# Forgetting attention: cumulated gates as two more columns of queries and keys

## The chip, the cores and the metric

The kernel runs on one core of a Trainium2 chip. The metric is the device time of one execution in microseconds; for the kernel before, three runs are given by their median, and one more was profiled. Each core has a tensor engine (TensorE, in the profile PE, with PEld for its weight loads), a vector engine (VectorE, DVE), a scalar engine (ScalarE, ACT), GpSimd (POOL) and a queue that issues transfers (SyncE, SP). They run their own instruction streams and wait for each other by semaphores.

## The reference

256 tokens of width 1024 pass through three blocks in float32: a state-space and attention block with two layers, a block with convolution, attention and a mixture of experts, and a third block with two attentions side by side. Only the second attention of the third block changes, the forgetting attention ("fox"): eight heads of 64 columns, a causal mask, and a bias that is the difference of cumulated log gates of query and key.

```python
def fox_attention(q, k, v, log_f):
    seq = q.shape[1]
    scale = 1.0 / math.sqrt(HEAD_DIM_B)
    cum = jnp.swapaxes(jnp.cumsum(log_f, axis=1), 1, 2)
    outs = []
    for i in range(seq // Q_BLOCK):
        lo, hi = i * Q_BLOCK, (i + 1) * Q_BLOCK
        s = jnp.einsum('bqhd,bkhd->bhqk', q[:, lo:hi], k[:, :hi],
                       preferred_element_type=jnp.float32) * scale
        s = s + (cum[:, :, lo:hi, None] - cum[:, :, None, :hi])
        qp = lo + jnp.arange(Q_BLOCK)
        kp = jnp.arange(hi)
        s = jnp.where(kp[None, :] <= qp[:, None], s, -jnp.inf)
        p = jax.nn.softmax(s, axis=-1).astype(v.dtype)
        outs.append(jnp.einsum('bhqk,bkhd->bqhd', p, v[:, :hi]))
    return jnp.concatenate(outs, axis=1)
```

Its inputs are `qb` and `kb`, the normalised products of the tokens with two parts of `w_in`, and `log_f`, the log-sigmoid of eight gate columns. The other attention of the block ("mla", latent attention) has products of 96 columns per head and a mask by chunks. Both results are gated, multiplied with a branch matrix each, merged by two sigmoid gates and multiplied with `w_out`.

## The kernel before, in words

Activations stay in SBUF as 256 tokens in two tiles of 128 partitions or, turned, as columns of 256 tokens. Weights stream from memory into a ring of six slots. PSUM has eight banks of 512 float32 columns, given out in turn (`fresh`, L651): a product waits until what lay in its bank before has been copied out.

Blocks 1 and 2 are not touched. In block 3 (`last_block` on each engine) the work is cut into generators: `proj` (40 steps of weight products), `foxprep` (norm, gates and turns of fox's queries and keys), `mlaprep` (the same for latent attention), `fox` and `mla` (the attentions, 34 steps each). `last_order` (L165) writes the order in which every engine takes their steps, in 40 turns: in a turn first a step of `proj` (on VectorE last), one of `foxprep`, from turn 7 on two of `fox`, from turn 23 on two of `mla`, then one or two of `mlaprep`. No engine leaves this order: an instruction that waits holds all behind it.

Fox goes over four blocks: two query tiles times two groups of four heads. A block's eight steps stand in four turns: scores in the first, the transposes of the probabilities in the last. With the first query tile a head has 128 keys, with the second 256. On TensorE a head is (`fox_scores`, L1421): a product of 64-row slices of `qbT` and `kbT`, and beside it, in the same bank, the negated cumulated gate of the keys as a product of the negated log gates, spread over 128 columns, with a triangle (`tri`):

```python
                te.matmul(ps[:, 0:nk], L3.qbT[64 * half:64 * half + 64, hd // 2, qb * 128:qb * 128 + 128],
                          L3.kbT[64 * half:64 * half + 64, hd // 2, 0:nk], start=True, stop=True)
                m = te.matmul(ps[:, 256:384], bc(L3.nlf[:, hd:hd + 1], 128), tri[:, :], start=True, stop=True)
```

and for the second query tile two more, with the triangle and with ones (L1428, L1429). VectorE's `fox_scores` (L3062) then adds the query's cumulated gate and the mask and scales the product: two operations per head with 128 keys, three with 256. Latent attention has one product per head (`mla_scores`, L1415), and one or two operations on VectorE (L3054).

The turns ahead of it (`fox_prep`, L1331): the cumulation of the gates (three small products, L1336 to L1338), then 16 transposes of 128 columns, two heads each, into four banks. ScalarE and VectorE copy two banks each (`out_copy`). `mla_prep` (L1349) turns five slices of the latent vectors, then multiplies them with `uq` and `ukv`, and eleven steps later turns queries and keys per head (96 columns). All transposes stand at L664, nearly all weight products at L676, the output product at L1471. VectorE's `mla_prep` (L2972) normalises the latent vectors (L2980, L2981) and later the queries and keys (L2999 to L3044).

Of the kernel before, what the change touches and what calls it, by code (L numbers as in the profile page):

```python
# [7 lines left out]
ALU = mybir.AluOpType  # L8
# [156 lines left out]
def last_order(proj_last=False):  # L165

    out, n = [], dict(proj=0, foxprep=0, mlaprep=0, fox=0, mla=0)
    total = dict(proj=40, foxprep=7, mlaprep=25, fox=34, mla=34)
# [47 lines left out]
def program(nc, x, w_in, conv_w, conv_b, dt_bias, a_log, d_skip, ssm_norm_w, sinks, w_out, ln_g, ln_b,  # L216
# [6 lines left out]
    with ctx:  # L223
# [174 lines left out]
        class L3:  # L398
# [17 lines left out]
            qbT = ar(21312, 4, 256)  # L416
            kbT = ar(22336, 4, 256)
            msk = ar(23360, 2, 128)
# [5 lines left out]
            ksq = [ar(12352 + 1280 * tt, 512) for tt in range(2)]  # L424
# [222 lines left out]
        def tensor_program(te):  # L647
# [683 lines left out]
            def fox_prep():  # L1331
# [155 lines left out]
        def scalar_program(se):  # L1487
# [377 lines left out]
            def last_proj():  # L1865
# [20 lines left out]
            def fox_prep():  # L1886
# [7 lines left out]
                yield  # L1894
                for o, dst in ((0, L3.qbT), (512, L3.kbT)):
                    out_copy(("qkT", o, 0), dst[:, 0:2, :], bank("qkT", o, 0)[:, :].rearrange("p (a n) -> p a n", a=2))
                    yield

            def mla_prep():
# [23 lines left out]
                ready(*[("ev", n, i, k) for n in ("qa", "kva") for i in range(2) for k in range(2)])  # L1923
# [38 lines left out]
            def last_block():  # L1962
# [9 lines left out]
                for tt in range(2):  # L1972
                    out_copy(("qb", tt), L3.qkb[:, tt, 0:512], bank("qb", tt)[:, :])
                in_order(last_order(), dict(
                    proj=last_proj(), foxprep=fox_prep(), mlaprep=mla_prep(), fox=last_attention("fox", L3.scB, L3.pTB, 1.0),
# [10 lines left out]
        def vector_program(ve):  # L1986
# [947 lines left out]
            def fox_prep():  # L2934
# [11 lines left out]
                for tt in range(2):  # L2946
# [4 lines left out]
                    for k, o in ((0, L3.C_QB), (8, L3.C_KB)):  # L2951
                        ve.tensor_tensor(q3[:, k:k + 8, :], q3[:, k:k + 8, :], rows(prm[:, o:o + 64], 8), ALU.mult
# [9 lines left out]
                ve.tensor_tensor(lf, lf, nlf, ALU.subtract).then_inc(*v.step())  # L2962
                behind()
                ve.tensor_scalar(nlf, lf, -1.0, None, ALU.mult).then_inc(*v.done("lf"))
                yield
                v.wait_ge(*at.of("mm", "cum"))
                ve.tensor_copy(L3.cum, bank("cum")[:, 0:16]).then_inc(*v.done("ev", "cum"))
                for o, dst in ((0, L3.qbT), (512, L3.kbT)):
                    out_copy(("qkT", o, 1), dst[:, 2:4, :], bank("qkT", o, 1)[:, :].rearrange("p (a n) -> p a n", a=2))
# [84 lines left out]
            def mla_scores(sc, k, qb, hd, nk):  # L3054
                ps, dst, i = bank("sc", "mla", k, hd % 4), sc[:, hd % 4, :], hd % 4
                ready(("mm", "sc", "mla", k, i), ("masks",))
                if qb:
                    ve.tensor_copy(dst[:, 0:128], ps[:, 0:128]).then_inc(*v.step())
                ve.tensor_tensor(dst[:, nk - 128:nk], ps[:, nk - 128:nk], L3.msk[:, 0, :], ALU.add
                                 ).then_inc(*v.done("ev", "sc", "mla", k, i))  # L3060

            def fox_scores(sc, k, qb, hd, nk):  # L3062
                ps, dst, i = bank("sc", "fox", k, hd % 4), sc[:, hd % 4, :], hd % 4
                ready(("mm", "sc", "fox", k, i), ("masks",), ("ev", "cum"))
                cq = L3.cum[:, 8 * qb + hd:8 * qb + hd + 1]
                if qb:
                    ve.tensor_scalar(dst[:, 0:128], ps[:, 256:384], cq, None, ALU.add).then_inc(*v.step())
                ve.scalar_tensor_tensor(dst[:, nk - 128:nk], ps[:, 128 + nk:256 + nk], cq, L3.msk[:, 1, :],
                                        ALU.add, ALU.add).then_inc(*v.step())
                behind()  # L3070
# [298 lines left out]
```

## Time and profile before

| | us |
|---|---|
| median of 3 runs | 1951.5 (1950.1 to 1953.34) |
| profiled execution | 1948.61 |
| its span | 1946.9 |
| TensorE busy in the span | 1583.3 (81%) |
| VectorE busy | 690.6 (35%) |
| ScalarE busy | 302.3 (16%) |

The span runs from the first to the last instruction of the profiled execution; 1.7 us of that execution lie around it. Times below are us from the start of the span. A busy share is an average over stages with different limits, so a change in one stage is read in that stage: block 3 is the part from about 1677 us on.

### The profile page before, as it was taken

The numbers are of one execution on the slowest core, as the hardware profiler recorded it, in microseconds if no ns is written. First come the engines' busy times: TensorE is split into PE (matmuls) and PEld (weight loads), VectorE is DVE, ScalarE is ACT, GpSimd is POOL, SyncE is SP. The second block draws the span as 40 slices with busy tenths as digits, with TensorE's granted clock in tenths as the row PEclk, the third lists the DMA queues.
The fourth block names the chain that finished last, engine by engine and source line by source line (L and its number), as shares of the span: only waits on it lengthen the run. The fifth ranks groups of instructions, "written<-read, shape, count | busy, mean of one in ns | idle before, by whom it ended". The sixth has DMA issues, their size and how long they took to land.

```text
span 1946.9 us, 22318 instructions
## 1 busy us (share of the span) xinstructions
PE 1583.3 (81%) x9722; PEld 963.2 (49%) x9722; DVE 690.6 (35%) x1451; ACT 302.3 (16%) x804; POOL 12.6 (1%) x37
## 2 busy tenths in 40 slices
PE   9999999999999999775655665655656465999999
PEld 7675567755699995222221222212222112457886
DVE  2673455634486864212110111111111101145533
ACT  0243313433122102000000000000000000223220
POOL 0000000000000000000000000000000000000000
PEclk9999999999999999988787888778888778999999
DMA  9751276414243456999999999999999999944200
GB/s 377 270 147 52 88 290 217 130 44 165 102 163 141 174 217 263 428 432 432 430 430 431 430 430 432 430 427 431 425 423 430 433 430 428 341 151 176 97 32 22
DMA packets 87787, 554.48 MB, mean 285 GB/s; under 512 B 4512, under 2 KB 11424, under 8 KB 74112
## 3 DMA queue, kind: packets, MB, share of 16 engines
q1 hardware_dynamic: 86544, 548.81, 70.1%
q0 software_dynamic: 1136, 4.10, 0.6%
q8 instruction: 84, 1.38, 0.3%
q14 instruction: 23, 0.19, 0.0%
HBM read 551.85 MB, written 1.05 MB: 284 GB/s over the span
## 4 chain that ended last, share of the span: by engine, by line
PE 59%; DMA 35%; DVE 4%; ACT 1%; issue 0%; SPq 0%; POOL 0%; DVEq 0%; ACTq 0%; POOLq 0%
PE bank L676 27%; DMA ring<-in_w 22%; DMA arena<-in_w 13%; PE bank L1153 8%; PE bank L703 6%; PE bank L685 6%; PE bank L1181 3%; PE bank L664 2%; PE bank L1471 1%; PE bank L874 1%; PE bank L808 1%; PE bank L788 1%; DMA prm<-in_pk 1%; DVE arena L2123 0%; PE bank L1424 0%
## 5 line engine op out<-in xcount | busy, mean ns | idle before, releaser
L1153 PE MATMUL bank<-ring,arena 128*32 128x512 f32 x1216 | 285.6, 729 | 153.7 <-DMA arena<-in_w 101.0
L676 PE MATMUL bank<-arena,ring 128*128 128x128 f32 (+1 forms) x2528 | 393.6, 315 | 0.5 <-DVE arena L3081 0.5
L676 PEld LDWEIGHTS bank<-arena,ring 128*128 128x128 f32 x2528 | 357.1, 191 | 28.0 <-issue 4.3
L1153 PE MATMUL bank<-arena 128*32 128x512 f32 x832 | 228.4, 720 | 104.7 <-DMA ring<-in_w 104.7
L1153 PEld LDWEIGHTS bank<-ring,arena 128*32 128x32 f32 x1216 | 71.3, 131 | 276.3 <-issue 276.3
L676 PE MATMUL bank<-ring,arena 128*128 128x512 f32 (+3 forms) x520 | 205.2, 544 | 1.7 <-DVE ring L2418 0.8
L1153 PEld LDWEIGHTS bank<-arena 128*32 128x32 f32 x832 | 55.8, 129 | 189.2 <-issue 189.0
L1181 PE MATMUL bank<-ring,arena 128*32 128x512 f32 x576 | 118.0, 645 | 25.7 <-DMA arena<-in_w 17.1
L676 PEld LDWEIGHTS bank<-ring,arena 128*128 128x128 f32 x520 | 96.1, 190 | 84.1 <-issue 72.3
L703 PE MATMUL bank<-ring,arena 128*128 128x512 f32 (+1 forms) x320 | 129.2, 561 | 2.2 <-DMA ring<-in_w_vd 1.0
L685 PE MATMUL bank<-arena,ring 128*64 128x256 f32 x1024 | 112.7, 380 | 0.0
L1181 PE MATMUL bank<-arena 128*32 128x512 f32 x384 | 95.3, 653 | 16.8 <-DMA ring<-in_w 16.8
L2780 DVE TENSOR_TENSOR arena<-arena,bank 128x512 f32<-128x512 f32 x16 | 11.0, 687 | 270.7 <-PE bank L1153 270.7
L2777 DVE SCALAR_TENSOR_TENSOR arena<-arena,tmp 128x512 f32<-128x512 f32 x16 | 11.1, 692 | 244.1 <-ACT arena L1809 244.1
L1124 PE MATMUL bank<-arena 128*128 128x128 f32 x512 | 73.1, 310 | 30.0 <-DVE arena L2759 28.6
L703 PEld LDWEIGHTS bank<-ring,arena 128*128 128x128 f32 x320 | 61.1, 194 | 65.4 <-issue 56.9
L1124 PEld LDWEIGHTS bank<-arena 128*128 128x128 f32 x512 | 69.8, 223 | 45.2 <-DVE arena L2759 41.3
L685 PEld LDWEIGHTS bank<-arena,ring 128*64 128x64 f32 x1024 | 72.7, 137 | 37.3 <-issue 1.3
L1812 ACT COPY arena<-bank 128x512 f32<-128x512 f32 x16 | 9.4, 586 | 389.5 <-PE bank L1167 389.5
L1195 PE MATMUL bank<-arena 128*128 128x512 f32 x120 | 57.9, 615 | 13.5 <-DVE arena L2789 13.5
L2789 DVE COPY arena<-bank 128x512 f32<-128x512 f32 x15 | 10.4, 692 | 161.1 <-PE bank L1181 161.1
L1181 PEld LDWEIGHTS bank<-ring,arena 128*32 128x32 f32 x576 | 32.2, 118 | 67.1 <-issue 63.0
(403 smaller groups left out, 1513.9 us busy)
## 6 DMA issues: line engine op xcount, KB each, us to landing
ring<-in_w SPq DMA_DIRECT2D x53, 4096.0 KB, 31.6
arena<-in_w SPq DMA_DIRECT2D x35, 4096.0 KB, 38.0
ring<-in_w_in SPq DMA_DIRECT2D x40, 2048.0 KB, 8.2
ring<-in_w_mod SPq DMA_DIRECT2D x6, 2048.0 KB, 12.4
ring<-in_w_out SPq DMA_DIRECT2D x6, 2048.0 KB, 7.9
arena<-in_w SPq DMA_DIRECT2D x6, 2048.0 KB, 10.5
ring<-in_w SPq DMA_DIRECT2D x6, 2048.0 KB, 12.1
ring<-in_w_out SPq DMA_DIRECT2D x16, 512.0 KB, 9.0
```

The source lines that it names most:

```text
L664: i = te.transpose(ps[0:m, o:o + k], src, ident[0:k, 0:k])
L676: i = te.matmul(ps, lhsT, rhs, start=n0 + k == 0, stop=n0 + k == n - 1)
L685: i = te.matmul(ps[64 * a:64 * a + 64, 0:256], wv[:, c, col[a]:col[a] + 64], srcT[:, c, :], start=c == 0, stop=c == kc - 1)
L703: i = te.matmul(ps, srcT[:, c, 128 * tt:128 * tt + 128], wv[:, c, o:o + n], start=n0 + k == 0, stop=n0 + k == total - 1)
L788: i = te.matmul(pss[a][:, 256 * gi:256 * gi + nk], L1.qT[64 * a:64 * a + 64, 4 * kp + 2 * g2 + gi, qb * 128:qb * 128 + 128], L1.kT[64 * a: ...
L808: i = te.matmul(ps[64 * a:64 * a + 64, 0:128], L1.vt[:, j if qb else 0, 64 * kv:64 * kv + 64], L1.pT[:, g % 2, nk * a + 128 * j:nk * a + 1 ...
L874: m = te.matmul(ps[:, 64 * i:64 * i + 64], L1.Mt[:, i, :], L1.xdt[:, tt, 64 * hd:64 * hd + 64], start=True, stop=True)
L1124: m = te.matmul(P[4 + j][:, 128 * i:128 * i + 128], LM.u[:, tt, 128 * c:128 * c + 128], LM.Ss[:, f, 128 * tt:128 * tt + 128], start=tt == ...
L1153: m = te.matmul(ps[32 * j:32 * j + 32, :], LM.xg[:, f, 128 * k + 32 * j:128 * k + 32 * j + 32], vs[j][:, 512 * (k % 2):512 * (k % 2) + 512 ...
L1181: m = te.matmul(pss[n][32 * j:32 * j + 32, :], LM.hT[:, 128 * k + 32 * j:128 * k + 32 * j + 32], vs[j][:, 512 * n:512 * n + 512], start=k ...
L1195: te.matmul(ps[:, :], LM.SwT[:, 128 * tt:128 * tt + 128], LM.yy[:, 512 * n:512 * n + 512], start=True, stop=True).then_inc(*t.done("mm", * ...
L1471: m = te.matmul(ps[:, 0:n], L3.mga[:, c, 128 * tt:128 * tt + 128], weights(("wo3", g))[:, c, o:o + n], start=c == 0, stop=c == 7)
```

## The change

The bias is taken into the product. The normalised queries and keys of a head go into rows of 66 columns (`qf`, `kf`) in place of 64: the query's 65th column is 1 and its 66th is 8 times its cumulated gate, the key's 65th is -8 times its cumulated gate and its 66th is 1. A product over 66 rows then gives 8 times the biased score, and the factor 0.125 moves into the exponential. The cumulation on TensorE stays. Each head is now turned by itself: 32 transposes of 66 columns into eight banks, after VectorE has written the cumulated columns ("forget"), a step later than before (`foxprep` has eight steps, `fox` starts in turn 8). `masked` adds a mask 256 wide in one VectorE operation per head, for both attentions. The mask now lies in the router's weight tile; the new tiles take room of the branch gates, whose writers (ScalarE) and the squares of latent attention get waits for the transposes and for fox's last scores.

```diff
@@ last_order @@
-    total = dict(proj=40, foxprep=7, mlaprep=25, fox=34, mla=34)
+    total = dict(proj=40, foxprep=8, mlaprep=25, fox=34, mla=34)
...
-        add("fox", 0 if turn < 7 else 2)
+        add("fox", 0 if turn < 8 else 2)
@@ class L3 @@
-            qbT = ar(21312, 4, 256)
-            kbT = ar(22336, 4, 256)
-            msk = ar(23360, 2, 128)
+            qf, kf = (ar(o, 1056).rearrange("p (t h n) -> p t h n", t=2, n=66) for o in (11584, 23360))
+            qbT = ar(13632, 8, 256)
+            kbT = ar(21312, 8, 256)
+            msk = wr[:, :, :].rearrange("p a b -> p (a b)")[:, 0:512].rearrange("p (a b) -> p a b", b=256)
...
-            ksq = [ar(12352 + 1280 * tt, 512) for tt in range(2)]
+            ksq = [ar(12352, 512), ar(3584, 512)]
@@ TensorE, fox_prep @@
-                ready(("qkb",))
-                for o in (0, 512):
-                    for j in range(2):
-                        turn(("qkT", o, j), [(256 * i + 128 * tt, L3.qkb[:, tt, o + 128 * (2 * j + i):
-                                                                      o + 128 * (2 * j + i) + 128])
+                yield
+                ready(("qkb",), ("forget",), ("masks",))
+                for o, src in ((0, L3.qf), (512, L3.kf)):
+                    for j in range(4):
+                        turn(("qkT", o, j), [(256 * i + 128 * tt, src[:, tt, 2 * j + i, :])
                                              for i in range(2) for tt in range(2)])
@@ TensorE, fox_scores @@
-                ps, half = fresh("sc", "fox", k, hd % 4), hd % 2
-                ready(*[("ev", "qkT", o, j) for o in (0, 512) for j in range(2)], ("lf",))
-                te.matmul(ps[:, 0:nk], L3.qbT[64 * half:64 * half + 64, hd // 2, qb * 128:qb * 128 + 128],
-                          L3.kbT[64 * half:64 * half + 64, hd // 2, 0:nk], start=True, stop=True)
-                m = te.matmul(ps[:, 256:384], bc(L3.nlf[:, hd:hd + 1], 128), tri[:, :], start=True, stop=True)
-                if qb:
-                    te.matmul(ps[:, 384:512], bc(L3.nlf[:, 8 + hd:9 + hd], 128), tri[:, :], start=True, stop=False)
-                    m = te.matmul(ps[:, 384:512], bc(L3.nlf[:, hd:hd + 1], 128), ones[:, :], start=False, stop=True)
-                m.then_inc(*t.done("mm", "sc", "fox", k, hd % 4))
+                ps = fresh("sc", "fox", k, hd % 4)
+                ready(*[("ev", "qkT", o, j) for o in (0, 512) for j in range(4)])
+                te.matmul(ps[:, 0:nk], L3.qbT[0:66, hd, qb * 128:qb * 128 + 128], L3.kbT[0:66, hd, 0:nk],
+                          start=True, stop=True).then_inc(*t.done("mm", "sc", "fox", k, hd % 4))
@@ ScalarE, last_proj, fox_prep and mla_prep @@
-                        a.wait_ge(*at.of("mm", name, i))
+                        ready(("mm", name, i), ("qkb", "read") if name == "mga" else ("mm", "sc", "fox", 3, 3))
...
-                    out_copy(("qkT", o, 0), dst[:, 0:2, :], bank("qkT", o, 0)[:, :].rearrange("p (a n) -> p a n", a=2))
+                    for j in (0, 2):
+                        out_copy(("qkT", o, j), dst[0:66, 2 * j:2 * j + 2, :],
+                                 bank("qkT", o, j)[0:66, :].rearrange("p (a n) -> p a n", a=2))
...
-                ready(*[("ev", n, i, k) for n in ("qa", "kva") for i in range(2) for k in range(2)])
+                ready(*[("ev", n, i, k) for n in ("qa", "kva") for i in range(2) for k in range(2)], ("qkb", "read"))
@@ VectorE, fox_prep; its copies of banks 1 and 3 change like ScalarE's @@
-                        ve.tensor_tensor(q3[:, k:k + 8, :], q3[:, k:k + 8, :], rows(prm[:, o:o + 64], 8), ALU.mult
+                        ve.tensor_tensor(to[:, tt, :, 0:64], q3[:, k:k + 8, :], rows(prm[:, o:o + 64], 8), ALU.mult
...
-                ve.tensor_scalar(nlf, lf, -1.0, None, ALU.mult).then_inc(*v.done("lf"))
...
-                ve.tensor_copy(L3.cum, bank("cum")[:, 0:16]).then_inc(*v.done("ev", "cum"))
+                ready(("mm", "cum"), ("masks",))
+                cum = bank("cum")[:, 0:16].rearrange("p (t h b) -> p t h b", t=2, b=1)
+                ve.tensor_scalar(L3.qf[:, :, :, 65:66], cum, 8.0, None, ALU.mult).then_inc(*v.step())
+                ve.tensor_scalar(L3.kf[:, :, :, 64:65], cum, -8.0, None, ALU.mult).then_inc(*v.done("forget"))
@@ VectorE, in place of mla_scores and fox_scores @@
+            def masked(kind, sc, k, qb, hd, nk):
+                i = hd % 4
+                ready(("mm", "sc", kind, k, i), ("masks",))
+                ve.tensor_tensor(sc[:, i, 0:nk], bank("sc", kind, k, i)[:, 0:nk],
+                                 L3.msk[:, 0 if kind == "mla" else 1, 256 - nk:256], ALU.add
+                                 ).then_inc(*v.done("ev", "sc", kind, k, i))
@@ GpSimd; the two affine selects move to the wider mask's second half @@
+            ge.memset(L3.qf[:, :, :, 64:65], 1.0).then_inc(*p.step())
+            ge.memset(L3.kf[:, :, :, 65:66], 1.0).then_inc(*p.step())
```

The first place where TensorE's order matters is the preparation: from the cumulation (on `tri`) to the scores of fox's first block. Before (transposes stand on `ident`, 128x512 is the values' product, 128x384 the latent queries, 128x256 the branch gates):

```order
L1336 MATMUL bank<-sm,tri 128x8
...
L664 MATMUL bank<-ident,arena 128x128 x18
L676 MATMUL bank<-ring,arena 128x512 x4
L664 MATMUL bank<-ident,arena 128x128 x8
L676 MATMUL bank<-ring,arena 128x384 x6
L676 MATMUL bank<-ring,arena 128x512 x4
L1424 MATMUL bank<-arena 128x128
L1426 MATMUL bank<-tri,sm 128x128
...
L676 MATMUL bank<-ring,arena 128x384 x6
L676 MATMUL bank<-arena,ring 128x256 x8
```

And now (the later file's lines; 66x128 are fox's transposes):

```order
L1337 MATMUL bank<-sm,tri 128x8
...
L665 MATMUL bank<-ident,arena 128x128 x10
L677 MATMUL bank<-ring,arena 128x512 x4
L665 MATMUL bank<-ident,arena 66x128 x16
L677 MATMUL bank<-ring,arena 128x384 x6
L677 MATMUL bank<-ring,arena 128x512 x4
L665 MATMUL bank<-ident,arena 66x128 x16
L677 MATMUL bank<-ring,arena 128x384 x6
L677 MATMUL bank<-arena,ring 128x256 x8
L1425 MATMUL bank<-arena 128x128 x4
```

The ten latent turns, which stood behind eight query transposes (18 in one row), follow the cumulation at once; fox's transposes moved behind the first and the second half of a values' product, and the first scores behind a branch gate's product.

The second place is around fox's fourth block and the turns of the latent queries and keys (96x128). Before:

```order
L1390 MATMUL bank<-arena 64x128 x4
L1424 MATMUL bank<-arena 128x256
L1426 MATMUL bank<-tri,sm 128x128
L1428 MATMUL bank<-tri,sm 128x128
L1429 MATMUL bank<-ones,sm 128x128
...
L664 MATMUL bank<-ident,arena 96x128 x8
L676 MATMUL bank<-arena,ring 128x256 x8
L664 MATMUL bank<-ident,arena 96x128 x8
```

And now:

```order
L665 MATMUL bank<-ident,arena 128x128 x4
L665 MATMUL bank<-ident,arena 96x128 x8
L677 MATMUL bank<-arena,ring 128x256 x8
L1391 MATMUL bank<-arena 64x128 x4
L1425 MATMUL bank<-arena 128x256 x4
L665 MATMUL bank<-ident,arena 96x128 x8
```

The first turns of the latent queries now stand ahead of the fourth block's scores, where they stood behind them.

## Rows read from the trace of the kernel before

**Rows 1.** The page's 40 slices: TensorE's granted clock in tenths of full speed

```profile
PEclk9999999999999999988787888778888778999999
```

**Rows 2.** Stretches in us, their length, busy us (instructions) by engine, clock, DMA

```profile
core 0: us, PE busy (x) PEld busy (x) DVE busy (x) ACT busy (x) POOL busy (x), PEclk, DMA share, GB/s
1000.00:1400.00 400.00, 239.94 (x1606) 95.17 (x1610) 60.60 (x125) 16.62 (x33) 0.00 (x0) 0.82 1.00 429
1677.00:1947.00 270.00, 264.02 (x1182) 187.11 (x1182) 114.80 (x304) 56.10 (x162) 1.83 (x4) 1.00 0.32 115
1780.00:1810.00 30.00, 30.00 (x154) 23.91 (x153) 24.21 (x70) 9.05 (x27) 0.00 (x0) 1.00 0.57 211
```

**Rows 3.** The chain that ended last, in block 3: start us, us, engine

```profile
1738.94 1.30 DVE arena L2014 x2
...
1916.20 27.52 PE bank L1471 x80
```

**Rows 4.** The timeline of PE, first block's scores: start us, us, instructions

```profile
1752.27 0.49 PE L1424 MATMUL bank<-arena 64*128 64x128 f32 x2
1752.68 0.49 PE L1426 MATMUL bank<-tri,sm 128*128 128x128 f32 x2
...
1755.51 4.04 PE L676 MATMUL bank<-ring,arena 128*128 128x384 f32 x12
```

**Rows 5.** The timeline of PE, third block's scores

```profile
1799.44 0.70 PE L1424 MATMUL bank<-arena 64*128 64x256 f32 x2
1800.06 0.49 PE L1426 MATMUL bank<-tri,sm 128*128 128x128 f32 x2
1800.39 0.39 PE L1428 MATMUL bank<-tri,sm 128*128 128x128 f32 x2
1800.61 0.39 PE L1429 MATMUL bank<-ones,sm 128*128 128x128 f32 x2
...
1805.31 10.53 PE L676 MATMUL bank<-arena,ring 128*128 128x256 f32 x48
```

**Rows 6.** The timeline of PE, latent attention's scores, first and third block

```profile
1847.11 1.16 PE L1418 MATMUL bank<-arena 96*128 96x128 f32 x8
1848.10 10.53 PE L676 MATMUL bank<-arena,ring 128*128 128x256 f32 x48
...
1879.05 1.99 PE L1418 MATMUL bank<-arena 96*128 96x256 f32 x8
1880.88 5.34 PE L676 MATMUL bank<-arena,ring 128*128 128x256 f32 x24
```

**Rows 7.** The timeline of PE, turns of the latent queries

```profile
1827.06 1.04 PE L664 MATMUL bank<-ident,arena 128*96 128x128 f32 x8
1827.94 3.62 PE L676 MATMUL bank<-arena,ring 128*128 128x256 f32 x16
```

**Rows 8.** The timeline of PE, cumulation, query transposes and latent turns

```profile
1737.25 0.28 PE L1336 MATMUL bank<-sm,tri 128*128 128x8 f32 x2
...
1737.83 2.02 PE L664 MATMUL bank<-ident,arena 128*128 128x128 f32 x16
1740.29 0.44 PE L664 MATMUL bank<-ident,arena 128*128 128x128 f32 x2 [0.43 <-DVE arena L2014]
1740.56 3.60 PE L676 MATMUL bank<-ring,arena 128*128 128x512 f32 x8
```

**Rows 9.** The timeline of DVE, end of gates, latent vectors, latent queries and keys

```profile
1736.49 0.17 DVE L2964 TENSOR_SCALAR sm<-sm 128x16 f32<-128x16 f32 x1
...
1738.36 0.35 DVE L2981 TENSOR_SCALAR arena<-arena,sm 128x256 f32<-128x256 f32 x1
...
1801.04 0.35 DVE L3067 TENSOR_SCALAR arena<-bank,sm 128x128 f32<-128x128 f32 x1 [1.19 <-PE bank L1429]
...
1815.96 0.29 DVE L3044 COPY arena<-arena 128x256 f32<-128x256 f32 x1
```

**Rows 10.** The timeline of ACT, copy of the values' second half

```profile
1752.38 0.58 ACT L1520 COPY arena<-bank 128x512 f32<-128x512 f32 x1 [4.89 <-PE bank L676]
```

More of the change, by code:

```diff
@@ L1894, in fox_prep @@
                 yield
+                yield
                 for o, dst in ((0, L3.qbT), (512, L3.kbT)):
-                    out_copy(("qkT", o, 0), dst[:, 0:2, :], bank("qkT", o, 0)[:, :].rearrange("p (a n) -> p a n", a=2))
+                    for j in (0, 2):
+                        out_copy(("qkT", o, j), dst[0:66, 2 * j:2 * j + 2, :],
+                                 bank("qkT", o, j)[0:66, :].rearrange("p (a n) -> p a n", a=2))
                     yield
@@ L1974, in last_block @@
                 in_order(last_order(), dict(
-                    proj=last_proj(), foxprep=fox_prep(), mlaprep=mla_prep(), fox=last_attention("fox", L3.scB, L3.pTB, 1.0),
+                    proj=last_proj(), foxprep=fox_prep(), mlaprep=mla_prep(), fox=last_attention("fox", L3.scB, L3.pTB, 0.125),
                     mla=last_attention("mla", L3.scA, L3.pTA, 1.0 / math.sqrt(96.0))))
@@ L2950, in fox_prep @@
                     behind()
-                    for k, o in ((0, L3.C_QB), (8, L3.C_KB)):
-                        ve.tensor_tensor(q3[:, k:k + 8, :], q3[:, k:k + 8, :], rows(prm[:, o:o + 64], 8), ALU.mult
+                    for k, o, to in ((0, L3.C_QB, L3.qf), (8, L3.C_KB, L3.kf)):
+                        ve.tensor_tensor(to[:, tt, :, 0:64], q3[:, k:k + 8, :], rows(prm[:, o:o + 64], 8), ALU.mult
                                          ).then_inc(*v.step())
@@ L2961, in fox_prep @@
                 behind()
-                ve.tensor_tensor(lf, lf, nlf, ALU.subtract).then_inc(*v.step())
-                behind()
-                ve.tensor_scalar(nlf, lf, -1.0, None, ALU.mult).then_inc(*v.done("lf"))
+                ve.tensor_tensor(lf, lf, nlf, ALU.subtract).then_inc(*v.done("lf"))
                 yield
-                v.wait_ge(*at.of("mm", "cum"))
-                ve.tensor_copy(L3.cum, bank("cum")[:, 0:16]).then_inc(*v.done("ev", "cum"))
+                ready(("mm", "cum"), ("masks",))
+                cum = bank("cum")[:, 0:16].rearrange("p (t h b) -> p t h b", t=2, b=1)
+                ve.tensor_scalar(L3.qf[:, :, :, 65:66], cum, 8.0, None, ALU.mult).then_inc(*v.step())
+                ve.tensor_scalar(L3.kf[:, :, :, 64:65], cum, -8.0, None, ALU.mult).then_inc(*v.done("forget"))
+                v.also("ev", "cum")
+                yield
                 for o, dst in ((0, L3.qbT), (512, L3.kbT)):
-                    out_copy(("qkT", o, 1), dst[:, 2:4, :], bank("qkT", o, 1)[:, :].rearrange("p (a n) -> p a n", a=2))
+                    for j in (1, 3):
+                        out_copy(("qkT", o, j), dst[0:66, 2 * j:2 * j + 2, :],
+                                 bank("qkT", o, j)[0:66, :].rearrange("p (a n) -> p a n", a=2))
                     yield
@@ L3052, in mla_prep, with last_attention @@
                             yield
[L3054 to L3070, printed above, removed]
-                ve.scalar_tensor_tensor(dst[:, 0:nk], ps[:, 0:nk], 0.125, dst[:, 0:nk], ALU.mult, ALU.add
-                                        ).then_inc(*v.done("ev", "sc", "fox", k, i))
-            def last_attention(kind, sc, pT, scores, scl, gT, gname, free):
+            def masked(kind, sc, k, qb, hd, nk):
[4 more added lines that the diff above has]
+                                 ).then_inc(*v.done("ev", "sc", kind, k, i))
+            def last_attention(kind, sc, pT, scl, gT, gname, free):
                 mx, sume = L3.small[kind]
@@ L3086, in last_attention @@
                     for i in range(4):
-                        scores(sc, k, qb, 4 * hb + i, nk)
+                        masked(kind, sc, k, qb, 4 * hb + i, nk)
                         if i == 1:
@@ L3139, in last_block @@
                     proj=last_proj(), foxprep=fox_prep(), mlaprep=mla_prep(),
-                    fox=last_attention("fox", L3.scB, L3.pTB, fox_scores, 1.0, L3.gbT, "gb3", ("qkb", "read")),
-                    mla=last_attention("mla", L3.scA, L3.pTA, mla_scores, 1.0 / math.sqrt(96.0), L3.gaT, "ga3",
+                    fox=last_attention("fox", L3.scB, L3.pTB, 0.125, L3.gbT, "gb3", ("qkb", "read")),
+                    mla=last_attention("mla", L3.scA, L3.pTA, 1.0 / math.sqrt(96.0), L3.gaT, "ga3",
                                        ("mm", "kaT", 3))))
@@ L3233, in gpsimd_program @@
             ge.memset(L3.msk[:, :, :], 0.0).then_inc(*p.step())
+            ge.memset(L3.qf[:, :, :, 64:65], 1.0).then_inc(*p.step())
+            ge.memset(L3.kf[:, :, :, 65:66], 1.0).then_inc(*p.step())
             p.wait_ge(*p.last())
-            ge.affine_select(out=L3.msk[:, 0, 64:128], in_=L3.msk[:, 0, 64:128], compare_op=ALU.is_ge, fill=NEG,
+            ge.affine_select(out=L3.msk[:, 0, 192:256], in_=L3.msk[:, 0, 192:256], compare_op=ALU.is_ge, fill=NEG,
                              base=-64, pattern=[[0, 64]], channel_multiplier=1).then_inc(*p.step())
             p.wait_ge(*p.last())
-            ge.affine_select(out=L3.msk[:, 1, :], in_=L3.msk[:, 1, :], compare_op=ALU.is_ge, fill=NEG,
+            ge.affine_select(out=L3.msk[:, 1, 128:256], in_=L3.msk[:, 1, 128:256], compare_op=ALU.is_ge, fill=NEG,
                              base=0, pattern=[[-1, 128]], channel_multiplier=1).then_inc(*p.done("masks"))
```

## The prediction

> **What bounds the kernel now.** I read the page's slices first: the reader is to see that TensorE's granted clock reads 9 in the last six, after a long stage of 7 and 8 [rows 1]. Blocks 1 and 2 end at about 1677 us, in the 35th slice; the change lies in block 3, behind it. The table of stretches puts numbers on it: from 1677 to 1947 us TensorE is busy 264.0 of 270.0 us at a granted clock of 1.00 (2.4 GHz), while VectorE works 114.8 us, ScalarE 56.1 us, and the DMA engines are used to 0.32 [rows 2]. In the expert stage the same table shows the other picture: 239.9 of 400 us and a DMA share of 1.00 [rows 2]. So in block 3 time is TensorE time. The chain that ended last says the same: in this block it is TensorE rows from end to end, broken once by 1.30 us of VectorE at 1738.94 us, and its last link is the 27.52 us of the output product [rows 3]. What is taken off TensorE's stream here shortens the kernel by that much, as long as no other engine becomes late.
>
> How the timeline is read: a busy time includes the tail of a pipelined product, so I price a piece by the distance from its start to the start of what follows. One float32 product leaves two rows, one transpose one row.
>
> **What is removed from TensorE.** Each of the four blocks of forgetting attention multiplies four heads. In the first block a head is a product with 64 rows (1752.27 to 1752.68: 0.41 us) and one with the triangle; the four heads take 1752.27 to 1755.51, 3.24 us [rows 4]. The second block repeats this. In the third a head has a 64-row product with 256 columns (0.62 us) and three with triangle and ones (0.33, 0.22 and 0.32 us), and four heads take 1799.44 to 1805.31, 5.87 us [rows 5]; the fourth repeats that. Together 2 x 3.24 + 2 x 5.87 = 18.2 us.
>
> **What takes its place.** One product per head with 66 rows. The nearest rows are latent attention's 96-row products, of the same columns and in the same surroundings: four with 128 columns take 1847.11 to 1848.10, 0.99 us, four with 256 take 1879.05 to 1880.88, 1.83 us [rows 6]. That gives 2 x 0.99 + 2 x 1.83 = 5.6 us. The rows between which 66 lies differ: at the 64-row price (0.41 and 0.62 us each) the four blocks would be 2 x 4 x 0.41 + 2 x 4 x 0.62 = 8.2 us. I take the 96-row price, because the dear part of the old pieces sits at the change between row counts: the first triangle product behind a 64-row one takes 0.33 us, the next, of the same size, 0.22 us [rows 5]. A stream of 66-row products among 128-row ones is more like latent attention. The other end, 2.6 us more, stays for the range.
>
> The Trainium skill, TensorEngine Tiling (Array Packing), Key Properties, speaks against the change here: two tiles of 64 rows can work at once, which 66 rows forgo. By that rule the 64-row products of two heads would share their time, only half of their 8.2 us would be saved, and the gain would be smaller by 4.1 us. The trace doesn't bear it out: between any two 64-row products stands a product with the triangle, and each keeps its full 0.41 or 0.62 us [rows 4, 5]. The same section says that a change of tiling mode drains the engine, which the 0.33 against 0.22 us agrees with [rows 5].
>
> **What is added.** Turning per head takes 32 transposes instead of 16. Eight transposes with 96 columns take 1827.06 to 1827.94, 0.88 us [rows 7], so the 16 more cost 1.75 us.
>
> **The order around the preparation.** Before, eight query transposes stood between the cumulation and the turns of the latent vectors, and hid the VectorE work that those need. Now the latent turns follow the cumulation at once. The cumulation's three products start at 1737.25 and the next row at 1737.83 [rows 8]; the normalised latent vectors are there when VectorE's last product of 1738.36 + 0.35 us is done [rows 9], some 0.2 us earlier without the negation, a row of 0.17 us, and its wait [rows 9]. TensorE would wait from 1737.9 to about 1738.55: 0.65 us. In return the old wait of 0.43 us at 1740.29 for VectorE's copies [rows 8] goes, since no latent turn needs a bank that has just been filled. What is late next: the first key transposes take bank 4 and then bank 5, which holds the second half of the values' product, finished just ahead of them. ScalarE's copy of it starts 0.11 us behind its end and takes 0.58 us [rows 10]; 0.44 us of transposes covers part, and I set 0.35 us, with about 0.1 us for the signal. The other banks were emptied at least a product of 3.4 us earlier.
>
> **Edits that I cost at nothing.** The two cumulated columns are written by two small VectorE operations in place of a copy and a negation, while TensorE has 3.4 us of values' product (from 1740.56 in the trace of before) ahead of the query transposes [rows 8]. The four more copies out of banks, and ScalarE's 0.58 us each [rows 10], lie beside the products that follow; the first scores come a whole turn later than before, behind two projections. The masking takes one VectorE operation per head instead of up to three, which only shortens work beside TensorE. GpSimd fills its two columns and the wider mask right at the start of block 3, over 50 us ahead of their use. The waits of ScalarE's branch gates on the transposes and on the last scores are for work that the order puts several turns earlier. If this cover went, each of these would cost its own length, well under 1 us.
>
> **The sum.** -18.2 + 5.6 + 1.75 + 0.65 + 0.35 - 0.43 = -10.2 us (unrounded). The profiled execution took 1948.6 us (span 1946.9, 1.7 around it), 2.9 under the median of 1951.5. It would become 1938.4 us, and a median **1941.3 us**.
>
> **Rivals.** *New waits eat part of the gain.* TensorE reached the turns of latent queries at 1827.06 [rows 7]. The fourth block's scores now stand behind them, so all of the old 18.2 us are gone ahead of them, and three new blocks (3.8 us), the transposes (1.75) and the waits (0.57) have come: 12.1 us earlier, at about 1815.0. VectorE's normalisation, which they need, ended at 1815.96 + 0.29 = 1816.25 [rows 9], and VectorE was busy 24.2 of 30 us before that [rows 2]. If it doesn't move, TensorE waits 1.3 us. For it: that density. Against it: VectorE's own work stood behind its wait of 1.19 us for the third block's scores [rows 9], of which it now does less. With the 64-row price on top (2.6 us) the gain is 10.2 - 1.3 - 2.6 = 6.3 us: 1945.2 us.
>
> *The change doesn't pay.* The time comes off TensorE, but the weights are late at a later product and the gain shrinks below what can be measured. About 0.2%, 3.9 us, is what a measurement of this kernel can tell from no change. More than 6 us of new waiting would be needed; with a DMA share of 0.32 [rows 2] little speaks for it. About 1949 us.
>
> *Slower: the granted clock falls.* From the cumulation to the first scores TensorE now has 42 transposes, 4.6 us at the price above, in three bursts, two of them with a wait. If it were granted 1.2 GHz there, some 21 us of stream would take 42. From 14.1 us of stream at half clock on, it decides (10.2 + 3.9). Then the time is 1951.5 - 10.2 + 21 = 1962 us. For it: in the expert stage, where TensorE has been idle for long, the mean granted clock is 0.82 [rows 2]. Against it: 18 transposes at 1737.83 to 1740.7 with a wait among them [rows 8] left the clock of block 3 at 1.00 [rows 2]. The Trainium skill, TensorE: Matmul & The Clock Gate, Part 4, holds that transposes don't count as busy for the clock; the rows just named don't show that here.
>
> **Chances and range.** Forecast 0.80, new waits 0.12, doesn't pay 0.04, slower 0.04. So faster by over 0.2% has 0.92, within 0.2% 0.04, slower 0.04. The best case has no new wait (-11.2 us: 1940.3) and, with the 1.4 us by which the lowest run of before lies under the median and a little for rounding, reaches 1938.0; the other end takes in the case of new waits, with as little on top: 1946.0.
>
> **What would show it.** Right: the four blocks' scores at about 1.0, 1.0, 1.8 and 1.8 us from first to next start; eight transposes of 66 columns in 0.88 us; TensorE's wait at the latent turns near 0.65 us and at the key transposes near 0.35 us, no other above 0.5 us up to the output; the output product starting near 1906 instead of 1916 us; a clock of 1.00 throughout. Wrong: scores at 1.6 and 2.5 us (the 64-row price), a wait ahead of the latent queries' turns (VectorE became late), a longer output product or one that waits for weights, or a granted clock under 1.00 between 1737 and 1760 us.

## The result, and the profile after

| | before | after |
|---|---|---|
| median of 4 runs (us) | 1950.8 (1949.81 to 1953.34) | 1938.7 (1936.52 to 1939.45) |
| ratio | | 0.9944, 95% interval 0.9932 to 0.9955 |
| profiled execution, span (us) | 1948.61, 1946.9 | 1939.45, 1937.6 |

The change saves 12.1 us by the medians (8.8 to 13.3 us by the interval). The forecast was 1941.3 us; the measured time lies inside its range and 2.6 us under it. A profiled pair alone is too rough for a gain of this size: block 3's cumulation begins 1.42 us later in the profile of after, and what TensorE does ahead of it is not part of the change (over the profiles of this document it begins at 1733.67 to 1737.25 us in kernels with the old scores and at 1734.13 to 1738.77 us in those with the new). So every reading below uses one **stretch** of TensorE, from the start of the first cumulation product to the start of the first output product. Before it is 178.79 us (1737.25 [rows 8] to 1916.04 us), after 168.10 us (1738.67 to 1906.77 us, first and last row of the second fence below): 10.69 us less, where the sum said 10.2. The other 1.4 us of the 12.1 do not stand in this stretch, and the interval takes in 10.69 us. The last row of the stretch before, in TensorE's timeline, is:

```profile
1916.04 27.67 PE L1471 MATMUL bank<-ring,arena 128*128 128x512 f32 x80
```

In the timeline of TensorE (start us, us, instructions; in brackets the idle time and what ended it) these rows of after answer to [rows 4 to 8]:

```profile
1738.67 0.28 PE L1337 MATMUL bank<-sm,tri 128*128 128x8 f32 x2
...
1739.97 1.31 PE L665 MATMUL bank<-ident,arena 128*128 128x128 f32 x10 [0.57 <-DVE arena L2984]
1741.12 3.60 PE L677 MATMUL bank<-ring,arena 128*128 128x512 f32 x8
1744.56 1.91 PE L665 MATMUL bank<-ident,arena 128*66 128x128 f32 x16
1746.30 7.47 PE L677 MATMUL bank<-ring,arena 128*128 128x384 f32 x20
...
1753.61 0.60 PE L665 MATMUL bank<-ident,arena 128*66 128x128 f32 x4
1754.45 1.50 PE L665 MATMUL bank<-ident,arena 128*66 128x128 f32 x12 [0.24 <-ACT arena L1516]
1755.79 4.04 PE L677 MATMUL bank<-ring,arena 128*128 128x384 f32 x12
...
1763.11 1.06 PE L1425 MATMUL bank<-arena 66*128 66x128 f32 x8
1764.01 3.60 PE L677 MATMUL bank<-ring,arena 128*128 128x512 f32 x8
...
1801.82 1.99 PE L1425 MATMUL bank<-arena 66*128 66x256 f32 x8
1803.65 10.53 PE L677 MATMUL bank<-arena,ring 128*128 128x256 f32 x48
...
1814.91 1.53 PE L665 MATMUL bank<-ident,arena 128*128 128x128 f32 x12
...
1871.74 5.34 PE L677 MATMUL bank<-arena,ring 128*128 128x256 f32 x24
1876.93 0.66 PE L665 MATMUL bank<-ident,arena 128*128 128x128 f32 x4
...
1892.88 14.05 PE L677 MATMUL bank<-arena,ring 128*128 128x256 f32 x64 [0.49 <-DVE arena L3071]
1906.77 27.67 PE L1467 MATMUL bank<-ring,arena 128*128 128x512 f32 x80
```

The reader is to see three things. The first block's scores take 0.90 us (1763.11 to 1764.01) instead of 3.24, the third 1.83 (1801.82 to 1803.65) instead of 5.87; with the second (0.99) and fourth (1.83) that is 5.55 us in place of 18.21, or -12.66. Turning queries per head takes 16 transposes in 1.74 us (1744.56 to 1746.30), where eight stood. And the waits with a bracket are the only ones that the timeline marks for TensorE in this stretch: 0.57 us for the latent vectors, 0.24 us for ScalarE's copy, and 0.49 us late in latent attention, where before had 0.48 us.

The ledger of the stretch: scores -12.66, sixteen more transposes +1.75, the two new waits +0.81, the old wait of 0.43 us [rows 8] gone; together -10.5 us, and 0.16 us left. Most of that stands in latent attention, where transposes follow 24 rows of products: after 5.19 us now (1871.74 to 1876.93, and the same in the next block), after 5.26 (1880.88 [rows 6] to 1886.14) and 5.25 us before, 0.13 us in all. The table of stretches of after answers to [rows 2]; its clock column stays at 1.00:

```profile
1677.00:1938.00 261.00, 254.23 (x1145) 181.96 (x1143) 108.10 (x275) 58.34 (x166) 2.24 (x6) 1.00 0.34 122
1735.00:1760.00 25.00, 24.19 (x99) 14.50 (x98) 8.34 (x30) 7.20 (x15) 0.00 (x0) 1.00 0.37 135
```

### The profile page after: what moved, and what is told of

The parts are those of the page before. It is cut to its first block, busy times and chain, and to the rows that moved or that the text cites. A ratio compares the mean times of both kernels' runs of the same rounds, so it can differ in the third digit from the quotient of the medians.

```text
span 1937.6 us, 22198 instructions
## 1 busy us (share of the span) xinstructions
PE 1576.1 (81%) x9674; PEld 958.1 (49%) x9674; DVE 683.6 (35%) x1421; ACT 303.4 (16%) x806; POOL 13.0 (1%) x39
## 4 chain that ended last, share of the span: by engine, by line
PE 59%; DMA 35%; DVE 4%; ACT 1%; issue 1%; SPq 0%; POOL 0%; DVEq 0%; ACTq 0%; POOLq 0%
PE bank L677 26%; DMA ring<-in_w 22%; DMA arena<-in_w 12%; PE bank L1154 8%; PE bank L704 6%; PE bank L686 6%; PE bank L1182 3%; PE bank L665 3%; PE bank L1467 1%; PE bank L875 1%; PE bank L809 1%; PE bank L789 1%; DMA prm<-in_pk 1%; DVE arena L2122 0%; DVE arena L2402 0%
## 5 line engine op out<-in xcount | busy, mean ns | idle before, releaser
L1154 PE MATMUL bank<-ring,arena 128*32 128x512 f32 x1216 | 289.1, 732 | 152.0 <-DMA arena<-in_w 100.7
L1154 PE MATMUL bank<-arena 128*32 128x512 f32 x832 | 234.1, 734 | 100.2 <-DMA ring<-in_w 100.2
L1182 PE MATMUL bank<-ring,arena 128*32 128x512 f32 x576 | 119.3, 660 | 25.2 <-DMA arena<-in_w 13.9
L1182 PE MATMUL bank<-arena 128*32 128x512 f32 x384 | 93.9, 646 | 18.5 <-DMA ring<-in_w 18.5
## 6 DMA issues: line engine op xcount, KB each, us to landing
arena<-in_w SPq DMA_DIRECT2D x6, 2048.0 KB, 10.7
```

Source lines behind the costliest of these rows:

```text
L1154: m = te.matmul(ps[32 * j:32 * j + 32, :], LM.xg[:, f, 128 * k + 32 * j:128 * k + 32 * j + 32], vs[j][:, 512 * (k % 2):512 * (k % 2) + 512 ...
L1182: m = te.matmul(pss[n][32 * j:32 * j + 32, :], LM.hT[:, 128 * k + 32 * j:128 * k + 32 * j + 32], vs[j][:, 512 * n:512 * n + 512], start=k ...
```

## The experiments

**My theory**: TensorE's stream is what ends block 3, so the gain is what left the stream, and the dear part of it was the change between 64 and 128 rows. **Rivals**: the new order of the turns or VectorE's lighter masks bring part of it; 64-row products of two heads work side by side, and the change gives that up; transposes pull the clock down. Each run was compared with the kernel before on its own chip (medians 1948.81 us for the order alone, masks heavier, no triangle and 64 rows; 1947.21 for kinds together, scores twice and transposes twice; 1948.3 for masks in the shapes of before).

**The order alone.** The kernel before, with the turns after the cumulation one step later, as in the change:

```diff
-    total = dict(proj=40, foxprep=7, mlaprep=25, fox=34, mla=34)
+    total = dict(proj=40, foxprep=8, mlaprep=25, fox=34, mla=34)
...
-        add("fox", 0 if turn < 7 else 2)
+        add("fox", 0 if turn < 8 else 2)
```

(with a `yield` behind the cumulation on three engines.)

> The kernel before, with the new order alone: the transposes of queries and keys a step later, forgetting attention from turn 8 on, all products and VectorE operations as before. Same stretch of the profile (before 178.8). Theory: TensorE's work is the same; the latent turns wait some 0.6 us for VectorE, the old wait of 0.43 us goes: 178.5 to 179.3, no difference in time that can be measured. Rival (the order frees the gain): under 175.

Measured: 1947.36 us, ratio 0.9997 (0.9987 to 1.0006); stretch 179.01 us, scores 18.21 us as before. In TensorE's timeline:

```profile
1734.04 0.37 PE L1338 MATMUL bank<-sm,ones 128*128 128x8 f32 x2
1735.18 1.31 PE L664 MATMUL bank<-ident,arena 128*128 128x128 f32 x10 [0.78 <-DVE arena L2984]
```

The order alone saves no time: it trades the old wait of 0.43 us for one of 0.78 us. That wait is 0.57 us in the change, which has no negation in VectorE's stream; the prediction had put the negation at some 0.2 us.

**Masks heavier.** The changed kernel, with VectorE's masks done over again:

```diff
+                for _ in range((2 if qb else 1) if kind == "fox" else 1 if qb else 0):
+                    ve.tensor_tensor(sc[:, i, 0:nk], bank("sc", kind, k, i)[:, 0:nk],
+                                     L3.msk[:, 0 if kind == "mla" else 1, 256 - nk:256], ALU.add).then_inc(*v.step())
+                    behind()
```

> The changed kernel, with VectorE's masking again in as many operations per head as before (three or two for forgetting attention, two for latent attention with 256 keys), the extra ones being repeats. Measured in the profile from the first product of the cumulation to the first of the output product: 178.8 us before, 168.1 us in the changed kernel. Theory (only TensorE's stream counts): 168.1, within 0.4; the time within 0.1% of the changed kernel's. Rival (VectorE's relief is part of the gain): 170 or more.

Measured: 1940.43 us, ratio 0.9957 (0.994 to 0.9974); stretch 171.58 us. The scores take 5.55 us as in the change. That is outside what the theory allowed (168.1, within 0.4). The 3.5 us more are waits, most of them in latent attention's last blocks:

```profile
1811.54 0.66 PE L665 MATMUL bank<-ident,arena 128*128 128x128 f32 x4 [0.20 <-DVE arena L3096]
...
1876.05 0.66 PE L665 MATMUL bank<-ident,arena 128*128 128x128 f32 x4 [1.37 <-DVE arena L3096]
1885.73 1.99 PE L677 MATMUL bank<-arena,ring 128*128 128x256 f32 x8 [0.38 <-DVE arena L2913]
1888.45 0.66 PE L665 MATMUL bank<-ident,arena 128*128 128x128 f32 x4 [0.73 <-DVE arena L3096]
```

But this run is heavier than the kernel before: in latent attention it does two operations of 256 columns (0.42 us each), where before did two of 128 (0.29 us each). So it shows that VectorE's cover is thin, not that the lighter masks were part of the gain. The next run settles that.

**Masks in the shapes of before.** The changed kernel, with the masks of both attentions cut as in the kernel before (an extract):

```diff
-                ve.tensor_tensor(sc[:, i, 0:nk], bank("sc", kind, k, i)[:, 0:nk],
...
+                if qb:
+                    ve.tensor_scalar(dst[:, 0:128], ps[:, 0:128], 0.0, None, ALU.add).then_inc(*v.step())
+                ve.scalar_tensor_tensor(dst[:, nk - 128:nk], ps[:, nk - 128:nk], 0.0, m[:, 128:256],
+                                        ALU.add, ALU.add).then_inc(*v.step())
+                behind()
+                ve.scalar_tensor_tensor(dst[:, 0:nk], ps[:, 0:nk], 1.0, m[:, 256 - nk:256], ALU.mult, ALU.add
```

> The changed kernel with the masks of both attentions written in the shapes that the kernel before has there: three operations on a head of the second query block of the forgetting attention (128, 128 and 256 columns) and two on one of the first, a copy and an addition of 128 columns in the second block of the latent attention. TensorE's work is that of the change. If what VectorE saves counts for nothing (my theory: before, VectorE waited for TensorE at these operations), the stretch from the first cumulation product to the first output product is 168.1 us, as in the change, within 0.4. If the lighter masks are part of the gain, TensorE waits for VectorE once more and the stretch is 169 us or more (the run with heavier masks gave 171.6, but its added operations were wider than those of the kernel before).

Measured: 1938.18 us, ratio 0.995 (0.9936 to 0.9963); stretch 168.22 us, and no marked wait of TensorE that the change doesn't have. TensorE's timeline:

```profile
1737.27 0.28 PE L1337 MATMUL bank<-sm,tri 128*128 128x8 f32 x2
...
1870.35 5.35 PE L677 MATMUL bank<-arena,ring 128*128 128x256 f32 x24
1875.60 0.66 PE L665 MATMUL bank<-ident,arena 128*128 128x128 f32 x4
...
1905.49 27.67 PE L1467 MATMUL bank<-ring,arena 128*128 128x512 f32 x80
```

The transposes of latent attention follow after 5.25 us again, twice, in place of 5.19. So the lighter masks bring some 0.12 us of the 10.69, and no more.

**No triangle.** The kernel before, without the products that carry the gates; VectorE only scales and masks:

```diff
-                m = te.matmul(ps[:, 256:384], bc(L3.nlf[:, hd:hd + 1], 128), tri[:, :], start=True, stop=True)
-                if qb:
-                    te.matmul(ps[:, 384:512], bc(L3.nlf[:, 8 + hd:9 + hd], 128), tri[:, :], start=True, stop=False)
-                    m = te.matmul(ps[:, 384:512], bc(L3.nlf[:, hd:hd + 1], 128), ones[:, :], start=False, stop=True)
```

> The kernel before without the products with triangle and ones and without the bias (left out of the result), the 64-row products of four heads one behind the other, alternating between the two halves of the rows. Same stretch (before 178.8, scores 18.2 of it). If a 64-row product is dear by itself: scores 8.2, stretch 168.8. If only the change between row counts is dear: 5.6 plus 0.2 to 0.4 per block, scores 6.4 to 7.2, stretch 167.0 to 167.8. If two halves work at once, as the tiling rule has it: scores about 3 to 4, stretch 163.5 to 164.5.

Measured: 1932.68 us (one run), stretch 164.85 us. The scores take 3.95 us (1.16, 0.65, 1.07 and 1.07), nearest to the expectation for two halves at work at once. TensorE's second and third block:

```profile
1777.01 0.71 PE L1424 MATMUL bank<-arena 64*128 64x128 f32 x8
1777.66 1.56 PE L676 MATMUL bank<-arena,ring 128*128 128x256 f32 x6
...
1792.99 1.13 PE L1424 MATMUL bank<-arena 64*128 64x256 f32 x8
1794.06 2.21 PE L676 MATMUL bank<-arena,ring 128*128 128x256 f32 x9
```

Four heads of 64 rows and 256 columns take 1.07 us. One of them alone, between triangle products, took 0.62 us [rows 5]. The first block takes 1.16 us, the second 0.65 us for the same products: in the first the fourth head waits for its bank until ScalarE has copied it out, as the weight load (PEld) shows, and that is about 0.5 us of the 3.95:

```profile
1750.30 1.23 PE L1424 MATMUL bank<-arena 64*128 64x128 f32 x8
1751.04 0.29 PEld L1424 LDWEIGHTS bank<-arena 64*128 64x128 f32 x2 [0.23 <-ACT arena L1516]
```

**64 rows in one half.** The changed kernel, with the two gate rows left out of the product:

```diff
-                te.matmul(ps[:, 0:nk], L3.qbT[0:66, hd, qb * 128:qb * 128 + 128], L3.kbT[0:66, hd, 0:nk],
+                te.matmul(ps[:, 0:nk], L3.qbT[0:64, hd, qb * 128:qb * 128 + 128], L3.kbT[0:64, hd, 0:nk],
```

> The changed kernel with products over 64 of the 66 rows (the bias left out of the result), all heads in the lower half of the rows. Same stretch (changed kernel 168.1, scores 5.6 of it). If a 64-row product is dear by itself: 170.7. If only the change between row counts is dear: 0.8 to 1.6 more, 168.9 to 169.7. If 64 and 66 rows cost the same: 168.1.

Measured: 1940.35 us (one run), stretch 168.99 us, scores 6.01 us (1.08, 1.09, 1.92, 1.92). The third block:

```profile
1802.49 1.99 PE L1425 MATMUL bank<-arena 64*128 64x256 f32 x8
1804.41 10.63 PE L677 MATMUL bank<-arena,ring 128*128 128x256 f32 x48
```

The same four products of 64 rows, all in the lower half, take 1.92 us against 1.07 us with the heads in alternating halves: that is the side-by-side work. And 64 rows in one half are no cheaper than 66 (1.83 us): per block they cost some 0.1 us more within the scores (0.46 us over four), and as much again in the rows around them, mostly behind (0.43 us, the rest of the 0.89 us by which the stretch grew). That is the price of changing between 64 and 128 rows, into and out of a block.

**Kinds together.** The kernel before with all its products, in each block first the four of 64 rows, then those with triangle and ones:

```diff
+                    if kind == "fox":
+                        for step in range(2):
+                            for i in range(4):
+                                scores(k, qb, 4 * hb + i, nk, step)
+                            yield
```

> The kernel before with a block's products put in another order: first the 64-row products of its four heads, then all products with triangle and ones. No product is added or removed. Same stretch (before 178.8). Theory (the dear part of the old pieces is the change between 64 and 128 rows, some 0.36 us per head for there and back): 12 of 16 such pairs go, 4.4 us less, 174.4, the scores of a block 2.2 and 4.8 instead of 3.24 and 5.87. Rival (the products are dear in themselves): 178.8, within 0.5.

Measured: 1940.46 us, ratio 0.9963 (0.9948 to 0.9977); stretch 172.05 us, scores 11.48 us (2.15, 1.64, 3.85, 3.84). The third block begins:

```profile
1795.63 1.13 PE L1430 MATMUL bank<-arena 64*128 64x256 f32 x8
1796.70 0.49 PE L1433 MATMUL bank<-tri,sm 128*128 128x128 f32 x2
1797.02 0.39 PE L1435 MATMUL bank<-tri,sm 128*128 128x128 f32 x2
1797.24 0.39 PE L1436 MATMUL bank<-ones,sm 128*128 128x128 f32 x2
1797.47 0.39 PE L1433 MATMUL bank<-tri,sm 128*128 128x128 f32 x2
```

Nothing was removed, and 6.7 of the 18.2 us went. Only the first triangle product costs 0.32 us, each one after it 0.22 or 0.23; before, one in each head cost 0.33 us [rows 5]. And the four 64-row products take 1.07 us, as without any triangle. The expectation had priced the changes alone (4.4 us). Of the other 2.4 us most goes to the halves that work side by side again, which by the two runs above is worth 2.06 us (6.01 against 3.95 us). The wait for the bank in the first block is here too (2.15 against 1.64 us in the second), so mixing costs rather more than 6.7 us.

**Scores twice.** The changed kernel, every score product issued twice into the same bank:

```diff
                 te.matmul(ps[:, 0:nk], L3.qbT[0:66, hd, qb * 128:qb * 128 + 128], L3.kbT[0:66, hd, 0:nk],
+                          start=True, stop=True)
+                te.matmul(ps[:, 0:nk], L3.qbT[0:66, hd, qb * 128:qb * 128 + 128], L3.kbT[0:66, hd, 0:nk],
                           start=True, stop=True).then_inc(*t.done("mm", "sc", "fox", k, hd % 4))
```

> The changed kernel with each 66-row score product issued twice. Same stretch (changed kernel 168.1). Theory: TensorE's stream sets the time and a product costs 0.25 us with 128 and 0.46 us with 256 columns: 5.6 us more, 173.7, and the time rises as much. Rival (something else ends block 3, TensorE has room): less than 1 us more.

Measured: 1940.8 us, ratio 0.9971 (0.996 to 0.9982); scores 10.79 us, 5.24 us more, and the stretch 173.34 us, also 5.24 us more. The first pair of products of the first and of the second block:

```profile
1758.58 0.39 PE L1425 MATMUL bank<-arena 66*128 66x128 f32 x2
1758.80 0.39 PE L1427 MATMUL bank<-arena 66*128 66x128 f32 x2
...
1781.95 0.49 PE L1425 MATMUL bank<-arena 66*128 66x128 f32 x2
1782.27 0.39 PE L1427 MATMUL bank<-arena 66*128 66x128 f32 x2
```

What is put on TensorE here comes out at the end in full. That what is taken off does too is shown by kinds together (6.73 us off the scores, 6.74 off the stretch).

**Transposes twice.** The changed kernel, every transpose of fox's queries and keys done twice:

```diff
-                                             for i in range(2) for tt in range(2)])
+                                             for _ in range(2) for i in range(2) for tt in range(2)])
```

> The changed kernel with each of the 32 transposes of forgetting attention issued twice. Same stretch (changed kernel 168.1). Theory: 32 more at 0.109 us: 3.5 us more, 171.6, the granted clock of the stretch from 1737 to 1765 us still 1.00. Rival (transposes don't keep the clock up): a granted clock under 1.00 behind the bursts and over 6 us more.

Measured: 1941.47 us (one run), stretch 171.17 us. Timeline of TensorE, then the table of stretches:

```profile
1743.58 3.66 PE L665 MATMUL bank<-ident,arena 128*66 128x128 f32 x32
1747.08 3.39 PE L677 MATMUL bank<-ring,arena 128*128 128x384 f32 x10
```

```profile
1735.00:1765.00 30.00, 29.42 (x143) 20.16 (x142) 7.92 (x26) 6.33 (x14) 0.00 (x0) 1.00 0.38 128
```

Thirty-two transposes in a row take 3.50 us, 0.109 us each, and the granted clock stays at 1.00 (2.4 GHz). The stretch grew by 3.07 us for 3.5 us of transposes: the wait for ScalarE's copy has gone beneath them. Counted by distances it was 0.44 us: in the change the second sixteen transposes take 2.18 us (1753.61 to 1755.79, with the marked wait of 0.24 us among them), the first 1.74 us.

## Why the prediction was right

The profiled execution was to become 1938.4 us and became 1939.45 us, with block 3 beginning 1.42 us later. By its steps:

- **What bounds block 3.** TensorE's stream; shown in both directions, by the scores twice (+5.24 us in, +5.24 us out) and by kinds together (-6.73 in, -6.74 out); VectorE's masks in the old shapes cost 0.12 us.
- **Removed, 18.2 us.** 18.21 us by the same measure. It was right since it was read as distances in the order that stood there, mixing included.
- **In its place, 5.6 us.** 5.55 us. The choice of the 96-row price over the 64-row price (8.2 us) was right, and so was its reason: 64-row products next to each other cost 0.27 and 0.48 us each (1.08 and 1.92 for four), not 0.41 and 0.62 us.
- **Transposes, 1.75 us.** 16 with 66 columns take 1.74 us, like eight with 96 columns twice over.
- **Waits, 0.65 and 0.35 us.** 0.57 and 0.24 us, at the two places named, with the two releasers named; no third one.
- **Masks, put at nothing.** They were worth 0.12 us, by the masks in the shapes of before. With waits 0.19 us shorter than forecast (by their marked idle time) and scores 0.08 us cheaper, that is most of the difference between 10.2 and 10.69 us. The median came out lower still, 0.7 us above the lower end of the range; that part does not stand in the stretch, and nothing in the prediction's sum accounts for it.
- **The rival of new waits.** It did not happen. TensorE came to the latent queries' turns at 1815.4 us: they are the last eight of the twelve transposes at 1814.91 us. Counted from the cumulation that is 13.1 us earlier than before, where the sum had 12.1; it had left out that 0.59 us of products of probabilities and values (L1390) now stands behind the turns. But VectorE had finished the normalisation long before, at 1810.14 us instead of 1816.25 us. VectorE's timeline of after:

```profile
1799.62 0.96 DVE L3034 TENSOR_TENSOR arena<-arena,prm 128x768 f32<-128x768 f32 x1
...
1802.56 1.72 DVE L3060 TENSOR_TENSOR arena<-bank,wr 128x256 f32<-128x256 f32 x4 [0.33 <-PE bank L1425]
...
1809.85 0.29 DVE L3047 COPY arena<-arena 128x256 f32<-128x256 f32 x1
```

  "If it doesn't move" was the condition that failed, in part for the reason given against it: before, the third block's masks had waited 1.19 us [rows 9] and then three times 0.42 us for TensorE; now a wait of 0.33 us is left, and four operations in place of twelve. The largest single part is the new order, which the prediction did not name here. It puts about 2 us of the normalisation ahead of the third block's masks (L3034 above; before, its counterpart L3031 stood behind them), and the scaling of the probabilities behind the copy. The runs tell the parts: from the start of the third block's scores to the end of that copy it took 16.81 us before (1799.44 [rows 5] to 1816.25 us [rows 9]), 13.01 with the order alone, 10.11 with the change and the masks in the old shapes, and 8.32 in the change. TensorE needs 13.59 us for the same way (1801.82 to 1815.41 us). The row of L3031 before:

```profile
1809.13 0.96 DVE L3031 TENSOR_TENSOR arena<-arena,prm 128x768 f32<-128x768 f32 x1
```

  Start of the third block's scores and end of the copy, with the order alone:

```profile
1799.53 0.70 PE L1425 MATMUL bank<-arena 64*128 64x256 f32 x2
1812.25 0.29 DVE L3047 COPY arena<-arena 128x256 f32<-128x256 f32 x1
```

  And with the masks in the old shapes:

```profile
1800.43 1.99 PE L1425 MATMUL bank<-arena 66*128 66x256 f32 x8
1810.25 0.29 DVE L3047 COPY arena<-arena 128x256 f32<-128x256 f32 x1
```

  So the order brings 3.8 us of cover, the scores that come sooner 2.9 us and the lighter masks 1.8 us. The cover held without the lighter masks too.
- **The slower rival.** The clock stayed at 1.00, even with twice the transposes. The Trainium skill, TensorE: Matmul & The Clock Gate, Part 4, says that transposes don't count as busy for the clock; no run here shows that, and none refutes it, since the longest row of transposes is 3.50 us between products.
- **What the prediction had wrong** is a reading that did not enter the sum. It set aside the rule of the Trainium skill, TensorEngine Tiling (Array Packing), Key Properties, that two tiles of 64 rows can work at once, because each 64-row product of before kept its full time [rows 4, 5]. Those rows could not show it: a product of 128 rows stood between any two of them. Where they stand together the rule holds (1.07 against 1.92 us).

So the removed 18.2 us come apart like this: 3.95 us of 64-row pairs (no triangle, with 0.5 us of waiting for a bank in it), 7.5 us of triangle and ones products (11.48 - 3.95), and 6.7 us for mixing the two kinds (18.21 - 11.48). The change removes the last two, 14.2 us, and pays 1.6 us net (5.55 - 3.95) because 66 rows no longer fit two at a time, 1.75 us for transposes and 0.4 us of waits. More than half of its 10.7 us was to be had by reordering alone.

A version that kept the 64-row pairs and added the gates elsewhere would have at most the 3.25 us between the change (168.10) and the run without triangle (164.85) to win, 0.17% of the time and less than a measurement of this kernel can tell. It was not tried.

## What to carry to other kernels

Price a removed product by the distance to the next one in its own surroundings: short float32 products that alternate between row counts cost over half as much again as the same products sorted by kind (18.21 against 11.48 us here). So before rewriting the arithmetic, sort the products of a block by kind and look what is left. And where a wait depends on an engine that itself waits for TensorE, its finish moves with TensorE; do not hold it fixed in the sum, and look what a new order puts ahead of that wait.

## What was not expected of the hardware

- Two 64-row float32 products in different halves of the array work side by side, but only as neighbours in the stream: four with 256 columns take 1.07 us in alternating halves, 1.92 us in one half, and 0.62 us each with a 128-row product between them. Where the fourth waited for its bank, four with 128 columns took 1.16 in place of 0.65 us.
- A change between 64 and 128 rows costs about 0.1 us on each side: 0.46 us within and 0.43 us around four blocks, and 0.32 instead of 0.22 us for the first triangle product. Products of 66 rows showed no such price behind weight products (0.22 us at 1758.58 us of scores twice). Behind products of probabilities and values, whose result has 64 rows, the first one takes 0.32 us (at 1781.95 us of the same run).
